# A decoder layer in fp32: four late modulation steps are put behind earlier products of the qkv projection

**Profiler page.** One profiled execution on the slowest core, in us unless ns is written; L12 is line 12 of the kernel. 1 busy time (PEld: TensorE's weight loads), 2 busy tenths in 40 slices (PEclk: granted clock), 3 DMA queues, 4 the chain that ended last, 5 costly groups with the idle time before them and its releaser, 6 DMA issues.

```text
span 2264.3 us, 35975 instructions
## 1 busy us (share of the span) xinstructions
PE 2100.5 (93%) x15419; PEld 1927.7 (85%) x15419; DVE 701.0 (31%) x1824; ACT 477.9 (21%) x1310; POOL 151.7 (7%) x190
## 2 busy tenths in 40 slices
PE   2997999997999999999999999999999999999950
PEld 2655886664999999999999999999999999999950
DVE  5725555563231122222222222122212212221227
ACT  4102443341111111111111112111211121122111
POOL 1003000000000000000000000000000000000025
PEclk9998999996799999999999999999999999999985
DMA  9851110001966676777778899889999998999836
GB/s 345 251 117 38 38 38 19 19 19 44 330 212 210 225 229 230 243 237 256 248 246 272 266 313 309 306 302 312 307 307 306 306 313 294 316 303 308 278 121 260
DMA packets 376165, 514.83 MB, mean 227 GB/s; under 512 B 9790, under 2 KB 276418, under 8 KB 375970
## 3 DMA queue, kind: packets, MB, share of 16 engines
q1 hardware_dynamic: 359202, 458.23, 61.6%
q0 software_dynamic: 15200, 53.88, 6.4%
q10 hardware_dynamic: 1600, 0.36, 0.1%
HBM read 481.31 MB, written 30.08 MB: 226 GB/s over the span
## 4 chain that ended last, share of the span: by engine, by line
PE 85%; DVE 4%; issue 3%; POOL 2%; DMA 2%; SPq 2%; ACT 1%; POOLq 0%; ACTq 0%; DVEq 0%
PE ps L1383 43%; PE ps L1415 22%; PE ps L1259 5%; PE ps L1188 3%; PE ps L1266 3%; PE ps L1362 2%; PE ps L1232 2%; PE ps L1374 2%; POOL ring L514 2%; PE ps L1207 1%; DMA U<-in_w_mod 1%; SPq L381 1%; PE ps L1219 1%; DMA xr<-in_x 1%; PE ps L1284 1%
## 5 line engine op out<-in xcount | busy, mean ns | idle before, releaser
L1383 PE MATMUL ps<-U,ring 128*128 128x128 f32 (+7 forms) x8192 | 1011.3, 286 | 1.1 <-issue 1.1
L1383 PEld LDWEIGHTS ps<-U,ring 128*128 128x128 f32 x8192 | 1005.0, 191 | 1.3 <-issue 1.2
L1415 PE MATMUL ps<-U,ring 128*128 128x128 f32 (+7 forms) x4096 | 512.3, 286 | 0.0
L1415 PEld LDWEIGHTS ps<-U,ring 128*128 128x128 f32 x4096 | 501.9, 191 | 1.7 <-DVE U L1042 0.2
L1033 DVE TENSOR_SCALAR U<-ps,U 128x128 f32<-128x128 f32 (+7 forms) x256 | 93.5, 365 | 1220.6 <-PE ps L1383 1220.5
L688 ACT ACTIVATE U<-U 128x128 f32<-128x128 f32 (+7 forms) x256 | 82.1, 321 | 956.1 <-DVE U L1033 956.1
L695 ACT ACTIVATE U<-ps,U,modT 128x128 f32<-128x128 f32 (+7 forms) x256 | 120.7, 471 | 333.3 <-PE ps L1415 333.3
L1259 PE MATMUL ps<-ring 128*128 128x512 f32 x256 | 117.9, 615 | 4.4 <-DVE xr L873 4.4
L1259 PEld LDWEIGHTS ps<-ring 128*128 128x128 f32 x256 | 48.8, 195 | 65.0 <-issue 65.0
L680 ACT ACTIVATE U<-ps,modT,Af 128x128 f32<-128x128 f32 (+7 forms) x256 | 99.1, 471 | 17.6 <-PE ps L1362 17.5
L486 POOL DMA_INDIRECT U<-xn_d,U x44 | 45.1, 1025 | 772.0 <-PE ps L1362 747.6
(11 more groups left out here) (203 smaller groups left out, 1213.7 us busy)
## 6 DMA issues: line engine op xcount, KB each, us to landing
ring<-in_moe_w_in SPq DMA_DIRECT2D x256, 1024.0 KB, 7.6
ring<-in_moe_w_out SPq DMA_DIRECT2D x64, 2048.0 KB, 7.9
U<-in_w_mod SPq DMA_DIRECT2D x8, 2048.0 KB, 20.1
y_d<-U POOLq DMA_DIRECT2D x32, 512.0 KB, 6.9
ring<-in_w_mod SPq DMA_DIRECT2D x4, 2048.0 KB, 18.3
ring<-in_w_qkv SPq DMA_DIRECT2D x3, 2048.0 KB, 18.4
xr<-in_x SPq DMA_DIRECT2D x8, 512.0 KB, 13.3
ring<-in_w_o SPq DMA_DIRECT2D x2, 2048.0 KB, 7.9
```

The lines of the kernel that those rows point to most:

```text
L1383: return pe.matmul(bank(j % 4)[:, s * 256:s * 256 + n], w[:, k, s, (j % 2) * P:(j % 2 + 1) * P], xT[:, k, 0:n], start=(k == 0), stop=(k == ...
L1415: last = pe.matmul(bank(m % 4)[:, 0:n], w[:, k, (m % 4) * P:(m % 4 + 1) * P], actT[:, k, 0:n], start=(k == 0), stop=(k == KT - 1))
```

**Old kernel.**

| | before |
|---|---|
| median of 3 runs | 2267.87 us (2265.96 to 2270.94) |
| the profiled execution, its own time | 2265.96 us |
| its span in the trace | 2264.3 us |
| granted TensorE clock, mean | 0.964 |
| TensorE busy | 2100.5 us, 93% of the span |
| VectorE busy | 701.0 us, 31% |
| ScalarE busy | 477.9 us, 21% |
| DMA, mean over the span | 227 GB/s |

**Task.**

```python
c_act = jax.nn.silu(c)
mod = c_act @ w_mod[i] + b_mod[i]                       # (1, 1024) @ (1024, 6144)
sh_m, sc_m, g_m, sh_f, sc_f, g_f = jnp.split(mod, 6, axis=-1)
h = _rmsnorm(x, norm_mix_g[i]) * (1.0 + sc_m[:, None]) + sh_m[:, None]
m = _sliding_window_attention(h, w_qkv, b_qkv, w_o, b_o, sinks, rel_bias)   # begins with qkv = h @ w_qkv + b_qkv
x = x + g_m[:, None] * m
h = _rmsnorm(x, norm_ffn_g[i]) * (1.0 + sc_f[:, None]) + sh_f[:, None]
x = x + g_f[:, None] * _moe(h, router_w[i], router_b[i], moe_w_in[i], moe_b_in[i], moe_w_out[i], moe_b_out[i])
return _rmsnorm(x, final_norm_g)
```

**Patch.** One table is changed. The steps of pieces 8 to 11 are put behind groups 7, 10, 12 and 13, where they stood behind 11, 11, 16 and 17. With them VectorE's sums of pieces 10 and 11 move, to behind groups 7 and 10, where both stood behind 11. The loads of the pieces, the products and the waits of each step are the same.

```diff
-        mod_after = {1: (4,), 2: (5,), 3: (6,), 5: (7,), 11: (8, 9), 16: (10,), 17: (11,)}
+        mod_after = {1: (4,), 2: (5,), 3: (6,), 5: (7,), 7: (8,), 10: (9,), 12: (10,), 13: (11,)}
```

**Estimate beforehand.** The prediction took the late last pieces of the modulation weights, not arithmetic, as the bound. The stall's growth, 25.1 - 3.9 = 21.2 us, on 2267.9 gave 2289.1 us; range 2283 to 2295, chance of slower 0.95.

**After the run.** Slower: a run takes 0.91% more time than it did.

| | before | after |
|---|---|---|
| median | 2266.91 us (4 runs, 2263.81 to 2270.94) | 2287.91 us (4 runs, 2284.41 to 2290.04) |
| ratio to before | | 1.0091, 95% interval 1.0076 to 1.0107 |
| span of the profiled execution | 2264.3 us | 2286.1 us |
| TensorE busy | 2100.5 us | 2100.7 us |
| VectorE busy | 701.0 us | 700.6 us |

A forecast was written before the change was run, and what follows sets the result against it.

The forecast's parts named there:

- its landing does not move: On SyncE's queue: nothing ahead of piece 10 moves, so it still lands at 143.1 us.
- the forecast wait: On VectorE behind v group 7: it waits 33 us for piece 10, with the evacuations of groups 8 to 11 behind it.
- The size of the stall: On TensorE ahead of q group 12: its stall grows from 3.87 to about 25.1 us, until a bank frees at 149.5.
- The restart at a lower clock: On TensorE behind the stall: the slow restart, 1.6 us before and 1.7 after an earlier idle stretch, is paid once either way.
- The stall of before: On TensorE among the q groups: the 3.87 us wait for ScalarE's evacuation vanishes, as piece 11's sum is done near 157.
- The way to the other side: Piece 10 lands by 118 us, so 3.9 + 1.6 us go: 2262.4 us; chances 0.02 faster, 0.03 same.

**Why the prediction was right.**

The main cause of the 21.0 us: the new table puts VectorE's sum of piece 10 of the modulation weights ahead of the evacuations of the last four v groups (8 to 11). The piece lands only at about 143 us, and TensorE, which needs a bank of PSUM that one of those evacuations frees for its first q group (12), stands still for 24.08 us where it stood still for 3.87 before, ahead of a later q group. With only the step of piece 8 moved, and with it the sum of piece 10, the stall was 24.34 us and the kernel took 2287.28 us, against 2287.91 us after the whole change. With the new table kept and pieces 10 and 11 loaded early it took 2260.73 us, against 2265.86 us before.

- **What bounds this stretch is the late piece, and its landing does not move.** Piece 10 was forecast to land at 143.1 us in the new kernel too; VectorE began its sum at 142.96. VectorE's wait in front of it grew from 19.20 to 32.32 us (forecast: 33).
- **VectorE waits in its order, so what stands behind is held although its data is ready.** This was the forecast wait. Groups 8 to 10 were evacuated back to back from 148.87 us; the products of group 10 had ended at 120.9. It is held work, not added work: VectorE's busy time is 700.6 us against 701.0. The Trainium skill, "TensorE: Matmul & The Clock Gate", section "Architectural detail: the array is 16× 32×32, not 1× 128×128", calls the queue of VectorE a strict first-in, first-out one. The trace agrees, with 28 us between the products of group 10 and the evacuation.
- **The size of the stall.** The forecast was a stall of 25.1 us; it measured 24.08. TensorE ended v at 125.3 instead of the assumed 124.4 (0.5 us of it because everything from about 60 us on ran later in this execution), and it started again at 149.3 instead of the assumed 149.5. The growth is 24.08 - 3.87 = 20.2 us; with the later start, 0.5 us, and a first group behind the stall of 8.84 instead of 8.62 us it makes 20.9, and the first score products, behind q, start 20.97 us later. The forecast growth of 21.2 us for the kernel is close to the measured 21.0.
- **The restart at a lower clock is paid once either way.** The first q group behind the stall took 8.84 us, at a mean granted clock of 0.80, and the one behind it 7.11, at 1.00. Before, the group behind the short stall took 8.62 us at 0.82, and the next 7.11 at 1.00. That the mean granted clock from 124 to 150 us fell from 1.00 to 0.59, with TensorE idle for most of it, is no cost by itself.
- **The stall of before vanishes.** It had been the wait for ScalarE's first q evacuation, which needs the last sum. The prediction had the sum of piece 11 done near 157 us, ahead of that evacuation; it ended at 156.1, the evacuation came at 158.22, and the groups behind ran without a stall.
- **One path is missing from the prediction.** It named only the held evacuations, and gave the moved small products of pieces 10 and 11 on TensorE no cost. With the old order on VectorE and only those steps moved forward, TensorE itself stood 13.61 us at the first of them, and the kernel took 2281.25 us. In the whole change this wait is hidden behind the other, so the forecast did not suffer; but undoing the VectorE part alone would have given back only about 7 us of the 21.
- **The way to the other side.** The prediction put a time of 2262.4 us on a piece that lands early, 5.5 us under before. With the loads of pieces 10 and 11 issued ahead of the store of the bias rows and of the four copies of k it was 2260.73 us with the new table and 2260.65 us with the old one, 5.1 and 5.2 us under the 2265.86 us of before on that chip. With the new table and these early loads, piece 10 was issued at 92.6 us instead of 118.4 and landed after 13.5 instead of 24.7 us, so most of the gain in landing lies in the earlier issue. Whether the store or the copies hold the piece up more was not separated: the loads were moved ahead of both.

**What to carry to other kernels.**

Before work is moved up in the order of an engine, look when its last input lands and what stands behind it in that order: a wait that was hidden becomes a wait of every result behind it, and through the banks a wait of the matmuls. Two moved waits on one event do not add up: here the two parts of the change cost 21.4 and 15.4 us alone and 21.0 us together, so that undoing one of them can show little. Where the input is the late part, bring it forward: here moving two loads on the queue was worth 5.2 us with the old table, and the new one gained nothing on top.

**What the runs showed of the hardware.**

Slow transfers on a DMA queue held up the fast ones behind them. In the trace before, the store of the bias rows, 3 MB, took 45.0 us to land, and from 104 to 114 us, with the store and the copies of k on the queue, the DMA engines were busy for about nine tenths of the time at only 101 GB/s, with packets between 512 B and 2 KB alone:

```profile
DMA packets 656, 1.01 MB, mean 101 GB/s; under 512 B 0, under 2 KB 656, under 8 KB 656
```

These 656 packets are 1.5 KB each, the length of a row of the store; a row of the copies is 4 KB, so by their size the copies, though on the queue, were not yet moving. Pieces 10 and 11 were issued behind the store and the copies and landed after a median of 25.0 us; issued ahead of both, with the new table, they landed after 12.2 us. The store itself then took 40.1 us, and SyncE's next loads waited 1.1 us for it, at 141 us, while the first score products started only at 190.29. These are the issues of before and of the early loads (line, count, KB, median us to landing):

```profile
U<-in_w_mod SPq DMA_DIRECT2D x2, 2048.0 KB, 25.0
bias_rows_d<-U SPq DMA_DIRECT2D x1, 3072.0 KB, 45.0
```

```profile
U<-in_w_mod SPq DMA_DIRECT2D x2, 2048.0 KB, 12.2
bias_rows_d<-U SPq DMA_DIRECT2D x1, 3072.0 KB, 40.1
```

The other part of the delay is the issue itself. In the trace before, the four copies (L381) took 23.35 us on SyncE's queue, and the two pieces were issued only behind them. Whether the copies take that long by themselves, or because of the store ahead of them, no run shows:

```profile
94.96 23.35 SPq L381 DMA_DIRECT2D U<-U  x4
118.36 13.67 SPq L353 DMA_DIRECT2D U<-in_w_mod  x2
```

The Trainium skill, "DMA: Bandwidth & Descriptors", section "Queues, rings and completion order", says that each DMA engine consumes the descriptors of a ring in order. The trace agrees: from 104 to 114 us only packets of the store's size moved, and the same two pieces took 25.0 us behind the slow transfers and 12.2 us ahead of them.
